# Output projection of a hybrid attention trunk: another order of the seven products, two of them made bank by bank, and norms placed beside the last two

### Which function is being tuned?

```python
def post_norm(res, out, g, b):
    z = DN_ALPHA * res + out
    mu = z.mean(-1, keepdims=True)
    var = jnp.square(z - mu).mean(-1, keepdims=True)
    return (z - mu) * lax.rsqrt(var + LN_EPS) * g + b

def swa_layer(x, w_in, w_out, ...):
    ...
    return (o * jax.nn.silu(gate)) @ w_out

x = post_norm(x, out, ln_gain[i], ln_bias[i])
```

### What was edited?

The output projection gets its own order, with P3 ahead of P7: P3 is the fifth product (slots SO+8 and SO+9) and P7 the sixth. P5 and P3 are made bank by bank in every block: all 12 matmuls into the first bank, with both weight pairs of the product, and then the 12 into the second. `used` counts the first weight pair of such a product as free when the whole product is done. P5 is added to `z` as two operations of one bank each, at SO+7 and SO+8. In the last block the norm of tile 0 comes at SO+9, that of tile 1 at SO+11, and only tiles 2 and 3 are left for the end; tiles 2 and 3 are now normalised by VectorE alone, and the last tile is stored in two halves. The splits of the fifth and sixth operands and two loads of the next block's sums swap places accordingly. The retention layer's output sums (`ret_sums`) are written out in a function of their own and are the same as before.

```diff
-ORDER = {"vg": VG_ORDER, "ro": OUT_ORDER, "so": OUT_ORDER}
+SO_ORDER = ("P1", "P2", "P6", "P5", "P3", "P7", "P4")
...
+def by_bank(s, p):
+
+    return SO + 6 <= p < SO + 10 or s == NS - 1 and p >= SO + 10
+
+
 def used(g):
 
-    return g // NP * CUM[NP] + CUM[g % NP + 1] if g >= 0 else 0
-
-
-def by_bank(s, p):
-
-    return s == NS - 1 and p >= SO + 10
+    if g < 0:
+        return 0
+    s, p = divmod(g, NP)
+    return s * CUM[NP] + CUM[p + 1 + (by_bank(s, p) and PAIRS[p][3] == 0)]
...
-SO_SPLITS = {SO - 2: (0,), SO - 1: (1, 2), SO + 1: (3,), SO + 3: (4,), SO + 4: (5,), SO + 6: (6,), SO + 7: (7,)}
+SO_SPLITS = {SO - 2: (0,), SO - 1: (1, 2), SO + 1: (3,), SO + 3: (4,), SO + 5: (5,), SO + 6: (6,), SO + 7: (7,)}
...
-SUM_LOADS = {SO + 10: 1, SO + 12: 0, 1: 2, 3: 3}
+SUM_LOADS = {SO + 10: 1, SO + 12: 3, 1: 0, 3: 2}
...
+                if s == NS - 1 and t == NT - 1:
+                    sp.dma_start(out[rows, 0:512], z[:, t, 0:512]).then_inc(stored[t // 2], 16)
+                    sp.wait_ge(ln_dve, 8 * s + NT + t + 2)
+                    sp.dma_start(out[rows, 512:D], z[:, t, 512:D]).then_inc(stored[t // 2], 16)
...
+            def swa_sums(s, p):
+
+                i, last = p - SO, s == NS - 1
+                if i == 2:
+                    onto_z(s, SO + 1, "P1", 0, 0)
+                if i == 4 and last:
+                    more_z(s, SO + 3, "P2", "P1", 0, 0)
+                elif i == 4:
                     for t in range(2):
-                        more_z_sum(s, first + 6 * n - 1, "P3", "P6", t, 1)
+                        more_z_sum(s, SO + 3, "P2", "P1", t, 0)
+                if i == 5 and last:
+                    for t in range(2):
+                        half_stats(s, "so", "P2", t, 0)
+                if i == 6:
+                    onto_z(s, SO + 5, "P6", 0, 1)
+                if i in (7, 8):
+                    onto_z(s, SO + 7, "P5", i - 5, 1, 1)
+                if i == 10 and not last:
+                    for t in range(2):
+                        more_z_sum(s, SO + 9, "P3", "P6", t, 1)
                     for t in range(2):
                         centre(s, t)
...
+                if i == 12 and not last:
                     for t in (2, 3):
-                        onto_z(s, first + 7 * n - 1, "P4", t, 0, 1)
...
+                        more_z_sum(s, SO + 11, "P7", "P5", t, 1)
+                if i == 13 and not last:
+                    for t in (2, 3):
+                        onto_z(s, SO + 13, "P4", t, 0, 1)
+                    for t in (2, 3):
+                        centre(s, t)
...
+            def last_sum(s, t):
+
+                if t < 2:
+                    more_z(s, SO + 9, "P3", "P6", t, 1, 1)
+                else:
+                    onto_z(s, SO + 13, "P4", t, 0, 1)
+                ln_begin(s, 1, t)
+
+            def last_seventh(s, t):
+
+                more_z(s, SO + 11, "P7", "P5", t, 1, 1)
+                half_stats(s, "so", "P7", t, 1)
+
+            def last_halves(s, t):
+
+                ln_centre(t)
+                minus_mean(24 * s + 16 + NT + t, t)
+                ln_scale(t)
...
+                last_sum(s, 2)
+                ln_gain(2)
+                last_sum(s, 3)
+                ln_bias(s, 1, 2)
                 ln_gain(3)
-                ln_bias(s, 1, 3)
+                dve.wait_ge(dve_chain, chain[0])
+                dve.wait_ge(rstd_ready, 24 * s + 16 + NT + 4)
+                for c in range(2):
+                    cols = slice(c * 512, (c + 1) * 512)
+                    nc.vector.scalar_tensor_tensor(out=z[:, 3, cols], in0=z[:, 3, cols], scalar=rstd[:, 3:4],
+                                                   in1=gb[:, 1, cols], op0=ALU.mult, op1=add).then_inc(ln_dve, 1)
...
                     if SO <= p:
-                        if p < last_tail:
-                            output_sums(s, "so", p)
+                        swa_sums(s, p)
+                        if s == NS - 1 and p == SO + 9:
+                            dve.wait_ge(gb_loaded, 32 * (2 * s + 2))
+                            last_sum(s, 0)
+                            last_halves(s, 0)
                         if p not in (SO + 10, SO + 12):
                             make_lo(ahead(g))
                     for n in SO_SPLITS.get(p, ()):
                         split_so(s, n)
-                    if p in (SO, SO + 2, SO + 5):
+                    if p in (SO, SO + 2, SO + 3):
...
-                    if p == last_tail:
-                        for t in (2, 3):
-                            half_stats(s, "so", "P7", t, 1)
-                        last_norm(s)
                     if p in (SO + 10, SO + 12):
                         if s + 1 < NS:
                             split_x(s + 1, (p - SO - 10) // 2)
                         make_lo(ahead(g))
+                    if s == NS - 1 and p == SO + 10:
+                        last_sum(s, 1)
+                    if s == NS - 1 and p == SO + 11:
+                        last_seventh(s, 2)
+                        last_halves(s, 1)
+                    if s == NS - 1 and p == SO + 12:
+                        last_seventh(s, 3)
+                        last_norm(s)
```

More of the change, by code:

```diff
@@ L62 @@
         PAIRS += [(_kind, _c, None, i) for i in range(4)]
-PAIRS += [("so", 0, q, i) for q in OUT_ORDER for i in range(2)]
+PAIRS += [("so", 0, q, i) for q in SO_ORDER for i in range(2)]
 NP = len(PAIRS)
@@ L500, in build @@
                     ("P2", 1, lambda: o_part(0, 6, 8), 2, 4), ("P6", 6, lambda: s2_tmp[:], 0, 4),
-                    ("P5", 4, lambda: o_part(0, 0, 4), 0, 4), ("P7", 3, lambda: s3_tmp[:], 0, 4),
-                    ("P3", 7, lambda: o_part(0, 4, 8), 0, 4), ("P4", 5, lambda: o_part(1, 4, 8), 0, 4)]
+                    ("P5", 4, lambda: o_part(0, 0, 4), 0, 4), ("P3", 7, lambda: o_part(0, 4, 8), 0, 4),
+                    ("P7", 3, lambda: s3_tmp[:], 0, 4), ("P4", 5, lambda: o_part(1, 4, 8), 0, 4)]
         X_SUM_SLOT = (3, 4, 5, 7)
@@ L564, in store @@
             def store(s, t):
+                rows = slice(s * SB + t * P, s * SB + (t + 1) * P)
                 sp.wait_ge(ln_dve, 8 * s + NT + t + 1)
-                if s == NS - 1 and t < NT - 1:
+                if s == NS - 1 and t < 2:
                     sp.wait_ge(ln_pool, t + 1)
-                sp.dma_start(out[s * SB + t * P:s * SB + (t + 1) * P, :], z[:, t, :]).then_inc(stored[t // 2], 16)
+                if s == NS - 1 and t == NT - 1:
[3 more added lines that the diff above has]
+                else:
+                    sp.dma_start(out[rows, :], z[:, t, :]).then_inc(stored[t // 2], 16)
             def store_state(H):
@@ L608, in _ @@
                         n = SUM_LOADS[p]
-                        sp.wait_ge(products, used(to_load * NP - 1 if p < SO else s * NP + (SO + 9 if n == 0 else SO + 7)))
+                        sp.wait_ge(products, used(to_load * NP - 1 if p < SO else s * NP + (SO + 9 if n == 3 else SO + 7)))
                         wait_sums_stored(sp, to_load)
@@ L677, in _ @@
                 store(NS - 1, t)
-            for half_stored in stored:
-                sp.wait_ge(half_stored, 32 * NS)
+            sp.wait_ge(stored[0], 32 * NS)
+            sp.wait_ge(stored[1], 32 * NS + 16)
         @block.tensor
@@ L772, in strassen_pair @@
                     if i == 0:
-                        pe.wait_ge(so_split, 8 * s + {"P1": 1, "P2": 2, "P6": 4, "P5": 5, "P7": 6, "P3": 7, "P4": 8}[q])
+                        pe.wait_ge(so_split, 8 * s + {"P1": 1, "P2": 2, "P6": 4, "P5": 5, "P3": 6, "P7": 7, "P4": 8}[q])
                     elif q == "P2":
@@ L1391, in _ @@
                     if p == NP - 1 and s == NS - 1:
-                        for t in range(NT - 1):
+                        for t in range(2):
                             norm_last_z(t)
@@ L1630, in onto_z @@
                 zs, ps = z_and_acc(q, t, c, n)
-                total = zsum[:, t, c:c + 1] if n == 1 and s < NS - 1 else None
+                total = zsum[:, t, c:c + 1] if q == "P4" and n == 1 and s < NS - 1 else None
                 nc.vector.scalar_tensor_tensor(out=zs, in0=zs, scalar=ALPHA, in1=ps, op0=ALU.mult, op1=add,
@@ L1665, in half_stats, with ret_sums @@
                 mark(nc.vector.bn_stats(stats[:, t, c, :], z[:, t, c * 512:(c + 1) * 512]))
[L1667 to L1673, removed]
-                    for t in range(2):
[L1675 to L1678, removed]
+            def ret_sums(s, p):
+                i = p - RO
+                if i == 6:
+                    for t in range(2):
+                        dve.wait_ge(res_loaded[t], 16 * (s + 1))
+                    onto_z(s, RO + 3, "P1", 0, 0)
+                if i == 8:
+                    more_z(s, RO + 7, "P2", "P1", 0, 0)
+                if i == 9:
@@ L1679, in output_sums @@
                     for t in range(2):
[L1680 to L1683, removed]
+                        half_stats(s, "ro", "P2", t, 0)
+                if i == 12:
```

(75 more changed lines are left out.)

### Where does the old version spend its time?

One profiled execution on the slowest core, in us unless ns is written; L12 is line 12 of the kernel. 1 busy time (PEld: TensorE's weight loads), 2 busy tenths in 40 slices (PEclk: granted clock), 3 DMA queues, 4 the chain that ended last, 5 costly groups with the idle time before them and its releaser, 6 DMA issues.

```text
span 2344.7 us, 30793 instructions
## 1 busy us (share of the span) xinstructions
PE 2291.4 (98%) x11554; PEld 1895.7 (81%) x11554; DVE 1757.1 (75%) x2439; ACT 1160.5 (49%) x1701; POOL 336.0 (14%) x346
## 2 busy tenths in 40 slices
PE   8999999999999999999999999999999999999996
PEld 6878878878788888887888888888888888888885
DVE  7878798875857669887686866887578668788548
ACT  4344455366435445536654544553655445554563
POOL 1212211122010111012201001110210110011132
PEclk9999999999999999999999999999999999999998
DMA  8787668654725445864484554585267445454423
GB/s 307 268 284 244 231 228 297 221 181 141 254 90 177 145 131 175 282 221 171 152 279 126 168 165 135 176 269 184 73 194 256 127 133 162 133 188 156 120 88 126
DMA packets 211794, 437.07 MB, mean 186 GB/s; under 512 B 14848, under 2 KB 52240, under 8 KB 208064
## 3 DMA queue, kind: packets, MB, share of 16 engines
q1 hardware_dynamic: 197568, 369.28, 48.7%
q0 software_dynamic: 14080, 65.83, 7.7%
HBM read 373.45 MB, written 57.41 MB: 184 GB/s over the span
## 4 chain that ended last, share of the span: by engine, by line
PE 75%; DVE 14%; DMA 5%; issue 4%; ACT 1%; SPq 1%; POOL 0%; DVEq 0%; ACTq 0%
PE accs L686 21%; PE accs L688 20%; PE accs L687 20%; DVE w_lo L1415 4%; PE bank L686 3%; PE bank L688 3%; PE bank L687 3%; DMA stage<-ret_w_in 2%; DMA stage<-t_prep 1%; PE bank L792 1%; PE bank L977 1%; PE bank L961 1%; DVE z L1740 1%; ACT w_hi L1052 1%; PE bank L943 1%
## 5 line engine op out<-in xcount | busy, mean ns | idle before, releaser
L1415 DVE TENSOR_TENSOR w_lo<-stage,w_hi 128x1024 fp32r<-128x1024 f32 x524 | 644.0, 1235 | 350.4 <-ACT w_hi L1052 349.5
L1052 ACT ACTIVATE w_hi<-stage 128x1024 fp32r<-128x1024 f32 x524 | 550.9, 1056 | 510.6 <-DMA stage<-t_prep 186.4
L686 PE MATMUL accs<-w_hi,xs 128*128 128x512 f32 x1136 | 451.0, 397 | 11.2 <-DVE w_lo L1415 4.6
L688 PE MATMUL accs<-w_hi,xs 128*128 128x512 f32 x1136 | 444.5, 391 | 0.0
L687 PE MATMUL accs<-w_lo,xs 128*128 128x512 f32 x1136 | 444.1, 391 | 0.0
L686 PEld LDWEIGHTS accs<-w_hi,xs 128*128 128x128 f32 x1136 | 214.3, 189 | 59.2 <-issue 8.4
L688 PEld LDWEIGHTS accs<-w_hi,xs 128*128 128x128 f32 x1136 | 214.2, 189 | 45.6
L687 PEld LDWEIGHTS accs<-w_lo,xs 128*128 128x128 f32 x1136 | 214.5, 189 | 42.6
L686 PE MATMUL accs<-x_hi,w_hi 128*128 128x512 f32 (+1 forms) x640 | 244.2, 382 | 1.9 <-DVE qT L1839 1.3
L2114 POOL TENSOR_TENSOR rstd<-ve,half 128x1 f32<-128x1 f32 x96 | 79.5, 828 | 1137.6 <-DVE ve L1485 891.9
L688 PE MATMUL accs<-x_hi,w_lo 128*128 128x512 f32 (+1 forms) x640 | 236.5, 369 | 0.0
(11 more groups left out here) (207 smaller groups left out, 3761.4 us busy)
## 6 DMA issues: line engine op xcount, KB each, us to landing
stage<-t_prep SPq DMA_DIRECT2D x208, 512.0 KB, 4.7
stage<-ret_w_in SPq DMA_DIRECT2D x100, 512.0 KB, 4.0
stage<-ret_w_in SPq DMA_DIRECT2D x128, 256.0 KB, 3.0
stage<-swa_w_in SPq DMA_DIRECT2D x64, 512.0 KB, 4.2
t_prep<-t_buf POOLq DMA_DIRECT2D x28, 1024.0 KB, 5.2
stage<-ret_w_out SPq DMA_DIRECT2D x48, 512.0 KB, 3.8
cs<-rope_t SPq DMA_DIRECT2D x16, 1024.0 KB, 6.9
t_buf<-ret_w_in POOLq DMA_DIRECT2D x32, 512.0 KB, 8.8
```

What stands on the lines that cost most here:

```text
L686: mm(dst, lhs[0], rhs[0], start=start, stop=False, skip_group_check=reopened)
L688: return mm(dst, lhs[1], rhs[0], start=False, stop=stop, skip_group_check=reopened)
L1052: copy(w_hi[:, RING[g] % HS], stage[:, RING[g] % LS], ACT.Copy).then_inc(w_hi_made, 1)
L1415: nc.vector.tensor_tensor(w_lo[:, RING[g] % LS], stage[:, RING[g] % LS], w_hi[:, RING[g] % HS].bitcast(F32), sub).then_inc(w_split, 1)
```

### What were the times without the change?

| what | value |
|---|---|
| time, median of 3 runs | 2353.77 us (2348.64 to 2354.97) |
| the profiled execution: its time, its span | 2346.95 us, 2344.7 us |
| PE busy | 2291.4 us (98%) |
| PEld busy | 1895.7 us (81%) |
| DVE (VectorE) busy | 1757.1 us (75%) |
| ACT (ScalarE) busy | 1160.5 us (49%) |
| POOL (GpSimd) busy | 336.0 us (14%) |
| mean granted TensorE clock | 0.995 |
| chain that ended last | PE 75%, DVE 14%, DMA 5%, issue 4%, ACT 1% |

### What was predicted before the run?

The prediction took VectorE to bind the output projection almost as tightly as TensorE. Three blocks' losses less the last block's gain, 3 x 2.2 - 1.5, about 5 us, gave 2359 us, range 2350 to 2367 us.

### Did it help?

Slower: a run takes 1.3% more time than it did.

| | before | after |
|---|---|---|
| median, us | 2351.47 (6 runs, 2348.64 to 2357.86) | 2381.14 (6 runs, 2376.15 to 2386.61) |
| ratio, 95% interval | | 1.0129 (1.0114 to 1.0144) |
| span of the profiled execution, us | 2344.7 | 2378.3 |
| first matmul of P1 to the end of P4's time, blocks 1 to 4, us | 38.08, 38.08, 38.08, 38.71 | 48.84, 48.73, 50.13, 46.73 |
| start of the span to the first block's P1, us | 565.7 | 572.1 |

The change made the kernel 29.7 us slower. The row of the projection counts its 168 matmuls in the trace, from the start of its first to the start of the matmul that follows (in the last block, to the start of the last). So the projection itself lost 10.76, 10.65, 12.05 and 8.02 us, 41.5 us in all, the rest of the program 0.6 us, and the end got 8.5 us back. That is the 33.6 us between the two spans; the medians of the timed runs differ by less, 29.7 us.

What follows compares the result with a forecast made beforehand.

Steps and rivals of the forecast that it cites:

- the cost of a block: Each of the first three blocks: late products and weight pairs cost up to 4 us, likeliest 2.2 us after later stages.
- VectorE binds the projection almost as tightly as TensorE: Output projection: VectorE's operations follow each other about 1.14 us apart with no idle time.
- P4 waits up to 2.7 us for the reading of P7: Outside the last block: P7 is read behind two late weight pairs; P4, in the same banks, waits up to 2.7 us.
- each late load 4 us to land: Weight pairs released 2.7 us later: a load takes about 4 us, high and low parts over 2 us more.
- P5 starts 0.4 us late, and P3 about 1 us: All four blocks: P5 waits 0.4 us for its second weight pair, P3 about 1 us for VectorE to read P5's banks.
- The last block gains about 1.5 us: End of the last block: VectorE ends about 1 us earlier and the halved store saves another 0.5 us.
- Later stages take back some, so 2.2 us a block instead of 4: First three blocks: later stages may take back some of up to 4 us each, leaving 3 x 2.2 us.
- The slower case: First three blocks: nothing is taken back, 3 x 4.5 - 1.5 gives 12 us, so 2366 us; chance of slower 0.40.

### Why was the prediction wrong?

The forecast was 2359 us, with a range up to 2367 us and the likeliest result within 0.3%; the kernel took 2381.14 us against 2351.47 us, 1.3% slower. The step that failed is the cost of a block: about 4 us were forecast for each of the first three, with 1.8 us of them taken back later, and the projection lost 10.76, 10.65 and 12.05 us. The wait of P4, the last of the seven products, was mis-sized most, and the lower clock behind it was not counted at all.

**Main cause.** In each of the first three blocks P4 waited 5.1 to 6.1 us, 16.6 us in all, for VectorE to read P7 from the banks that P4 writes next, and then started at half clock. P7 was finished; its reading stood in VectorE's program behind two weight pairs, and the second of them came late, since its load goes into a buffer that P3 frees and P3, made bank by bank, frees both of its pairs only at its end. With the reading moved one slot ahead the kernel took 2367.0 us and the waits fell to 5.9 us; with products made pair by pair in the first three blocks it took 2366.5 us and they were 6.1 us; with both it took 2360.7 us and P4 did not wait. Releasing the first pair of a bank-by-bank product at its last use took the waits only to 13.0 us and the time to 2369.5 us, so most of the wait goes with making P5 and P3 bank by bank at all, not with the count.

Of the 41.5 us that the four projections lost, the waits of P4 in the first three blocks make 17 us (16.6 us and the restart of the matmuls), the slow matmuls behind them 6.2 us, the later starts of P5 and P3 there 10 us, and the last block 8.0 us.

- *VectorE binds the projection almost as tightly as TensorE.* Right, as far as it goes: VectorE was busy for 36 of the 38.1 us of each of the first three projections before, and every added wait of TensorE in them was for VectorE. But VectorE then stood idle itself, 7.3 us in 50 us around the third one, for high parts that came late, some for want of their load and some for a buffer that TensorE had still to free.
- *P4 waits up to 2.7 us for the reading of P7.* The mechanism was right and this is the term that was mis-sized most. Up to 2.2 us was measured with P5 and P3 made pair by pair; as changed it was 5.1 to 6.1 us. The estimate gave each late load 4 us to land. The row that it named for this shows two issues 7.6 us apart and no landing, but the size holds for such a load by itself: the page before has medians of 3.8 to 4.7 us. The trace shows the loads bunched: the two that P3 now releases together, the last pair of P4 and the first of the next block, were issued 0.9 us apart instead of 2.7 us, with the DMA engines full (a share of 1.03 of the stretch), and the high part of the second pair began 7.5 us after the issue instead of 4.4 us.
- *Nothing was allowed for the clock.* This cost was missing from the sum. After the idle 6.1 us the granted clock was 0.50 for 4.6 us, and 11 matmuls of P4 took 2.2 us more. P4 as a whole took 7.5, 7.2 and 7.8 us in the first three blocks instead of 5.4 us.
- *P5 starts 0.4 us late, and P3 about 1 us.* Both were too small against what came. P5 waited 1.35 us for its second weight pair, which a product made bank by bank needs one slot sooner, and P3 about 0.6 us for each of P5's two banks. From first matmul to first matmul this made 1.5 us and 1.9 us a block, where 0.4 us and 1 us were forecast.
- *The last block gains about 1.5 us.* Its two halves were missed and nearly cancel. The time after the last matmul fell from 17.8 to 9.3 us, but the last projection took 46.7 us instead of 38.7 us, with P4 waiting 3.35 us for P7's reading. The net is 0.5 us. Nor did it come about as forecast: counted from the start of the last projection VectorE ended 0.7 us later than before (53.2 us, not 52.5 us), not 1 us earlier, and the time from VectorE's end to that of the span fell by 1.2 us (4.4 to 3.2 us), not 0.5 us.
- *Later stages take back some, so 2.2 us a block instead of 4.* This was no more than a guess, and it is not what made the forecast miss: the projections and the end alone cost 33.0 us, and the medians differ by 29.7 us. Some was taken back: the first 96 matmuls behind a projection took 0.6, 1.0 and 1.2 us less, since TensorE no longer waited there for the reading of P4. The three whole stretches between projections took 5.8 us less, but traces of the same program differ by that much, so beyond 2.7 us it is open. The slower case added up 4.5 us a block, where its own terms of 0.4, 1 and 2.7 us make 4.1 us.

What is not settled: how the 7.5 us of that load divide between the bunching and the neighbouring traffic. The traces of the third block go with the bunching: with the two loads issued 0.9 us apart the second had landed 7.5 us after its issue, 1.4 us apart (first pair released at its last use) after 6.9 us, and 2.7 us apart (pair by pair, and before the change) after 4.5 and 4.4 us. But the issue times moved against the other loads too. No run changed the loads of the next block's data alone. Nor was the old order tried in the first three blocks with the new tail in the last.

### What carries over to other kernels?

When two products that share a PSUM bank are put next to each other, look at what stands ahead of the bank's reading in the reader's program: the wait is that of the latest thing in front of it, not the reading's own length. Making a product bank by bank frees a bank sooner and its weights later, and the second side delays the loads into the same buffers, five slots on in this ring of five. Give the release its exact count (10 us here), and look in the trace whether loads that leave together also land late together, as these did. Work moved from the tail beside the products is free only if the engine that does it has idle time there; VectorE was busy for 37.8 of the 39.1 us of the last projection before the change.

### What did the runs show of the hardware?

- The lower clock came behind idle time of TensorE, but how long it lasted did not follow from the length of that idle time. In the third block of the changed kernel 6.1 us of idle time were followed by a granted clock of 0.50 for 4.6 us. With the weight pair released at its last use, 4.6 us idle in the third block were followed by 0.50 for 4.6 us too, but 3.7 us idle in the second block by 1.00 over 4.6 us. With the reading of P7 one slot earlier, 1.9 us idle were followed by 1.00 over 4.6 us in the first block and by 0.63 in the second, where P4 took 7.1 us instead of 5.6 us. So the same wait costs nothing in one place and 1.6 us in another. Before the change the clock was 1.00 in the same products. The Trainium skill, "TensorE: Matmul & The Clock Gate", section "What's actually happening", says that the throttled state is the default and that activity lifts it, and lists two states, at 1.2 and 2.4 GHz; the 0.50 agrees with the lower.
- The same page, section "Wait — 56ns, not 53.3ns?", gives 426.7 ns from start to start for 512 columns at the lower level, and the trace has 427 ns. For the upper level it gives 215.7 ns; these matmuls start 226.5 ns apart (4.53 us for twenty), so here the measurement decides.
- Stretches whose program is the same differ by several us between profiles: up to the first block's projection, which nothing in the change touches, the eight profiles show 565.7 to 574.6 us. A difference of 3 us in one stretch of one trace is no evidence by itself.
